# Value products and q sums in two 64-column halves, with reordered first loads and a final norm by pairs, in a three-layer float32 kernel

**Profiler page.** The page is one execution under the profiler, slowest core; times in us unless marked ns, Lnnn a source line. Parts: engine busy times, 40 slices in busy tenths (PEclk is TensorE's granted clock), DMA queues, the critical chain, the costliest instruction groups (busy, mean ns, idle before and its releaser), DMA issues.

```text
span 2371.3 us, 37663 instructions
## 1 busy us (share of the span) xinstructions
PE 2333.3 (98%) x13848; PEld 2060.3 (87%) x13848; DVE 1571.4 (66%) x1873; ACT 1176.7 (50%) x1561; POOL 133.4 (6%) x102
## 2 busy tenths in 40 slices
PE   7999999999999999999999999999999999999997
PEld 5888898888898888888888888888888888888886
DVE  6678868666668656688756566677655655555555
ACT  5445744366654444557555445444544544543542
POOL 0002203000004000000000000012000000000002
PEclk9999999999999999999999999999999999999999
DMA  5545455444445655455655555555655655655653
GB/s 204 186 162 171 166 170 192 153 160 148 155 152 178 211 187 165 164 178 175 200 190 185 190 187 185 186 187 178 204 188 185 191 191 181 192 192 180 193 189 115
DMA packets 116800, 424.81 MB, mean 179 GB/s; under 512 B 13183, under 2 KB 13463, under 8 KB 116680
## 3 DMA queue, kind: packets, MB, share of 16 engines
q1 hardware_dynamic: 113472, 413.19, 52.8%
q0 software_dynamic: 2112, 7.43, 0.9%
q10 hardware_dynamic: 1096, 2.49, 0.3%
HBM read 420.88 MB, written 2.18 MB: 178 GB/s over the span
## 4 chain that ended last, share of the span: by engine, by line
PE 95%; DVE 3%; ACT 1%; issue 1%; DMA 0%; ACTq 0%; DVEq 0%
PE GP L436 57%; PE GP L441 29%; PE OP L528 1%; PE GP L399 1%; PE GP L401 1%; PE GP L400 1%; PE PT L491 1%; PE LOG L512 1%; DVE WL L1080 1%; ACT WH L749 1%; PE PT L650 0%; DMA X<-x_dram 0%; PE LOG L564 0%; DVE S L1580 0%; ACT H L781 0%
## 5 line engine op out<-in xcount | busy, mean ns | idle before, releaser
L1080 DVE TENSOR_TENSOR WL<-RAW,WH 128x1024 fp32r<-128x1024 f32 x784 | 976.6, 1256 | 668.9 <-ACT WH L749 665.3
L749 ACT ACTIVATE WH<-RAW 128x1024 fp32r<-128x1024 f32 x784 | 822.5, 1058 | 941.3 <-PE GP L441 881.8
L436 PE MATMUL GP<-H,WH 128*128 128x512 f32 x4064 | 1036.7, 397 | 12.6 <-ACT WH L749 12.3
L436 PEld LDWEIGHTS GP<-H,WH 128*128 128x128 f32 x4064 | 736.0, 190 | 152.6 <-ACT WH L749 12.3
L441 PEld LDWEIGHTS GP<-H,WL 128*128 128x128 f32 x4064 | 557.5, 191 | 40.7
L441 PE MATMUL GP<-H,WL 128*128 128x256 f32 x4064 | 569.0, 283 | 0.0
L436 PE MATMUL GP<-G,WH 128*128 128x512 f32 x1792 | 448.8, 392 | 0.6 <-ACT WH L749 0.6
L436 PEld LDWEIGHTS GP<-G,WH 128*128 128x128 f32 x1792 | 322.4, 189 | 58.2 <-ACT WH L749 0.8
L441 PEld LDWEIGHTS GP<-G,WL 128*128 128x128 f32 x1792 | 244.5, 190 | 17.5
L441 PE MATMUL GP<-G,WL 128*128 128x256 f32 x1792 | 249.9, 282 | 0.0
L1102 DVE TENSOR_TENSOR S<-GP,LO 128x512 f32<-128x512 f32 (+1 forms) x145 | 99.1, 684 | 13.5 <-ACT LO L761 12.8
(11 more groups left out here) (226 smaller groups left out, 1241.7 us busy)
## 6 DMA issues: line engine op xcount, KB each, us to landing
RAW<-w_dram SPq DMA_DIRECT2D x784, 512.0 KB, 3.7
B<-bias_rows POOLq DMA_DIRECT2D x14, 512.0 KB, 4.5
X<-x_dram ACTq DMA_DIRECT2D x4, 512.0 KB, 10.0
y_dram<-S SPq DMA_DIRECT2D x4, 512.0 KB, 2.6
ONEHOT<-onehot_dram ACTq DMA_DIRECT2D x1, 148.5 KB
small<-small_dram ACTq DMA_DIRECT2D x1, 130.0 KB, 4.1
ident<-const_dram ACTq DMA_DIRECT2D x1, 64.0 KB
bias_rows<-ROWS_SB POOLq DMA_DIRECT2D x1, 48.0 KB, 1.9
```

Of the source, the lines that this page charges most:

```text
L436: pe.matmul(ps[:, n], wh[:, k, n * P:(n + 1) * P], R2[:, k0 + 4 * j + k], start=(j == 0 and k == 0), stop=False, skip_group_check=True)
L749: act.activation(WH[:, slot], RAW[:, slot], ACT.Copy).then_inc(hi_ready, 1)
L1080: dve.tensor_tensor(WL[:, slot], RAW[:, slot], WH[:, slot].bitcast(F32), ALU.subtract)\
```

**Timings so far.**

| what | value |
|---|---|
| time, median of 3 runs | 2367.77 us (2364.8 to 2368.01) |
| profiled execution, its own time | 2373.04 us, its span 2371.3 us |
| busy | PE 98%, PEld 87%, DVE 66%, ACT 50%, POOL 6% |
| chain that ended last | PE 95%, DVE 3%, ACT 1%, issue 1% |
| granted TensorE clock, mean | 0.993 of full speed |
| DMA | 424.81 MB, mean 179 GB/s |
| value products (L528) | 336 matmul records, each with a load of 128x128 |
| q sums (L589 and L650) | 32 and 64 matmul records, each with a load of 128x128 |

**Computes.**

```python
q = rms_norm(dq.reshape(B, T, 16, 64), q_gain)      # the sum over 64 of q*q: "q sums"
k = rms_norm(dk, k_gain)
...
p = jax.nn.softmax(logits, axis=-1)
o = jnp.einsum('bhqk,bkhd->bqhd', p, v)             # "value products"
...
x = x + jnp.square(jax.nn.relu(h @ w_mlp_up)) @ w_mlp_down
return rms_norm_2(x, final_g)                       # the final norm
```

**Modification.** A helper `by_halves` issues a matmul as two, each with 64 of the 128 weight columns, and so with 64 of the output partitions; the value products and both kinds of q sums use it. The three bias-table products write to three different partition ranges. The four loads of X move to the queue of the slabs, each ahead of its slab; the gain of the first norm is loaded by itself, the other parameters behind the tables. A small activation runs ahead of the first use, and 24 matmuls on constants run on TensorE before the first block. The squares of the first norm move behind the four slabs' splits, and the ticks of bias tables, transposes and key sums come two later. At the end the last squares are taken and summed by pairs of tiles, the final gain is applied tile by tile as tiles are finished, the final multiply is by the inverse root alone, and the output is stored in five pieces, the last two of two tiles.

```diff
+LAST = ((0, 4), (4, 4), (8, 4), (12, 2), (14, 2))
+WARM = 24
...
         def _(sp):
             for k in range(AHEAD):
+                sp.dma_start(X[:, 4 * k:4 * k + 4, :], x_in[:, 4 * k:4 * k + 4, :]).then_inc(x_in_sem[k], 16)
                 sp.dma_start(RAW[:, k, :], w_in[k]).then_inc(raw_full[k], 16)
...
-            for n in range(4):
+            for n, (t, k) in enumerate(LAST):
                 sp.wait_ge(out_ready, n + 1)
-                sp.dma_start(out[:, 4 * n:4 * n + 4, :], S[:, 16 + 4 * n:20 + 4 * n, :]).then_inc(out_done, 16)
-            sp.wait_ge(out_done, 64)
+                sp.dma_start(out[:, t:t + k, :], S[:, 16 + t:16 + t + k, :]).then_inc(out_done, 16)
+            sp.wait_ge(out_done, 16 * len(LAST))
...
+            def by_halves(o, w, r, start, stop):
+                for m in range(2):
+                    c = slice(HD * m, HD * m + HD)
+                    mm = pe.matmul(o[c], w[:, c], r, start=start, stop=stop, skip_group_check=True)
+                return mm
...
-                            mm = pe.matmul(OP[:, c:c + a.hd], pts[:, (pk + k) % 2, b * P:(b + 1) * P],
-                                           v_of(4 * chunk + h, kt), start=(c == 0 and kt == 0),
-                                           stop=(kt == qt), skip_group_check=True)
+                            mm = by_halves(OP[:, c:c + a.hd], pts[:, (pk + k) % 2, b * P:(b + 1) * P],
+                                           v_of(4 * chunk + h, kt), start=(c == 0 and kt == 0), stop=(kt == qt))
...
-                for k, o in enumerate((LOG[0:32, 0, 0:ROWS], LOG[0:32, 1, 0:ROWS], OP[0:32, 0:ROWS])):
+                for k, o in enumerate((LOG[0:32, 0, 0:ROWS], LOG[32:64, 1, 0:ROWS], OP[64:96, 0:ROWS])):
...
+            pe.wait_ge(consts_set, 1)
+            for _ in range(WARM):
+                pe.matmul(OP[:, 0:P], ones[:, :], ones[:, :], start=True, stop=True)
             gemm(H2, tiles=0)
-            pe.wait_ge(consts_set, 1)
-            ssq(0)
...
             def tick1(n):
-                if n == 2:
+                if n == 0:
+                    ssq(0)
+                if n == 4:
                     bias_tables()
...
-                            mm = pe.matmul(LOG[:, 1, c:c + 2], SQ1[:, t, qt * P:(qt + 1) * P], pair[:, :],
-                                           start=True, stop=True, skip_group_check=True)
+                            mm = by_halves(LOG[:, 1, c:c + 2], SQ1[:, t, qt * P:(qt + 1) * P], pair[:, :],
+                                           start=True, stop=True)
...
-                            mm = pe.matmul(PT[:, 0, c:c + 2], SQ2[:, t, qt * P:(qt + 1) * P], pair[:, :],
-                                           start=True, stop=True, skip_group_check=True)
+                            mm = by_halves(PT[:, 0, c:c + 2], SQ2[:, t, qt * P:(qt + 1) * P], pair[:, :],
+                                           start=True, stop=True)
...
-                if k == 2:
-                    pe.wait_ge(once["last_squares"], 1)
+                if k in (2, 4):
+                    pe.wait_ge(last_squares, k // 2)
...
-            act.dma_start(small[:, :], small_in_dram).then_inc(small_in, 16)
-            for n in range(4):
-                act.dma_start(X[:, 4 * n:4 * n + 4, :], x_in[:, 4 * n:4 * n + 4, :]).then_inc(x_in_sem[n], 16)
+            act.dma_start(small[:, 0:NT], small_in_dram[:, 0:NT]).then_inc(gain_in, 16)
+            act.wait_ge(consts_set, 1)
+            act.activation(gg[:, 0:1], ones[:, 0:1], ACT.Copy).then_inc(act_step, 1)
             act.dma_start(TABS[:, :], tables_in).then_inc(consts_in, 16)
...
+            act.dma_start(small[:, NT:], small_in_dram[:, NT:]).then_inc(small_in, 16)
+            act.wait_ge(gain_in, 16)
             for n in range(4):
-                t = slice(4 * n, 4 * n + 4)
                 h_hi("g_even", 4 * n, 4, (x_in_sem[n], 16))
                 splits(1)
-                act.activation(S[:, 16 + 4 * n:20 + 4 * n, :], X[:, t, :], ACT.Square).then_inc(sq0_ready, 1)
-            block_splits()
+            for n in range(4):
+                act.activation(S[:, 16 + 4 * n:20 + 4 * n, :], X[:, 4 * n:4 * n + 4, :], ACT.Square)\
+                   .then_inc(sq0_ready, 1)
+                if n % 2:
+                    splits(1)
+            splits(2)
+            leave_low(4)
...
-            blk.add(8)
-            act.wait_ge(psum_free, blk.value)
-            act.activation(LAST_SQ, X[:, 12:16, :], ACT.Square).then_inc(once["last_squares"], 1)
+            blk.add(6)
+            for t in (0, 2):
+                act.wait_ge(psum_free, blk.add())
+                act.activation(LAST_SQ[:, t:t + 2, :], X[:, 12 + t:14 + t, :], ACT.Square).then_inc(last_squares, 1)
...
-            dve.wait_ge(sq0_ready, 4)
             for k in (16, 24):
+                dve.wait_ge(sq0_ready, 2 * (k // 8) - 2)
                 step(dve.tensor_tensor(S[:, k:k + 4, :], S[:, k:k + 4, :], S[:, k + 4:k + 8, :], ALU.add))
+                if k == 16:
+                    splits(1)
...
+            def last_gain(t0):
+                for t in (t0, t0 + 1):
+                    ins = dve.tensor_scalar(S[:, 16 + t, :], X[:, t, :], col("g_final", t), None, ALU.mult)
+                return ins
             for b in range(8):
                 splits(min(4, n_subs - sub.base))
                 add_residual(2 * b)
+                if b:
+                    last_gain(2 * b - 2)
+            dve.wait_ge(psum_free, blk.value)
+            step(last_gain(14))
             token_norm(4)
-            for t in range(NT):
-                ins = dve.scalar_tensor_tensor(out=S[:, 16 + t, :], in0=X[:, t, :], scalar=col("g_final", t),
-                                               in1=rs[:, :], op0=ALU.mult, op1=ALU.mult)
-                if t % 4 == 3:
-                    ins.then_inc(out_ready, 1)
+            for t, k in LAST:
+                s = S[:, 16 + t:16 + t + k, :]
+                dve.tensor_tensor(s, s, rs_of(k), ALU.mult).then_inc(out_ready, 1)
```

More of the change, by code:

```diff
@@ L342, in build @@
         consts_in = sem("consts_in")
-        small_in, sq0_ready = sem("small_in"), sem("sq0_ready")
+        gain_in, small_in, sq0_ready = sem("gain_in"), sem("small_in"), sem("sq0_ready")
         x_in_sem = [sem(f"x_in{k}") for k in range(4)]
@@ L359, in build @@
         o_ready, ot_ready, ot_taken, gated = sem("o_ready"), sem("ot_ready"), sem("ot_taken"), sem("gated")
-        out_ready, out_done = sem("out_ready"), sem("out_done")
+        out_ready, out_done, last_squares = sem("out_ready"), sem("out_done"), sem("last_squares")
         mix_ready = sem("mix_ready")
@@ L372, in build @@
             "sp_ready", "lru_taken", "decays", "a_squared", "m2_ready", "mult_ready", "gelu_ready",
-            "lru_ready", "last_squares")}
+            "lru_ready")}
         block = ctx.enter_context(nc.Block())
@@ L570, in tick1 @@
             def tick1(n):
-                if n == 2:
+                if n == 0:
+                    ssq(0)
+                if n == 4:
                     bias_tables()
-                if n == 3:
+                if n == 5:
                     transposes([(EA, EB)[b // 2][:, (b % 2) * P:(b % 2 + 1) * P] for b in range(4)],
                                (psum_free, 1), once["va_transposed"], (once["va_taken"], 1))
-                if n == 5:
+                if n == 7:
                     pe.wait_ge(once["ksq1"], 1)
@@ L756, in block_splits, with leave_low @@
                 splits(subs, tick)
+                leave_low(subs)
+            def leave_low(subs):
                 act.wait_ge(subs_used, used.add(subs))
@@ L858, in _ @@
                .then_inc(consts_in, 16)
-            act.wait_ge(small_in, 16)
+            act.dma_start(small[:, NT:], small_in_dram[:, NT:]).then_inc(small_in, 16)
+            act.wait_ge(gain_in, 16)
             for n in range(4):
-                t = slice(4 * n, 4 * n + 4)
                 h_hi("g_even", 4 * n, 4, (x_in_sem[n], 16))
                 splits(1)
-                act.activation(S[:, 16 + 4 * n:20 + 4 * n, :], X[:, t, :], ACT.Square).then_inc(sq0_ready, 1)
-            block_splits()
+            for n in range(4):
[5 more added lines that the diff above has]
+            leave_low(4)
             token_root()
             def tick1(n):
-                if n == 2:
+                if n == 4:
                     act.wait_ge(psum_free, 1)
                     act.activation(KSQ1[0:HD, :], EA[0:HD, :], ACT.Square).then_inc(once["ksq1"], 1)
-                if n == 6:
+                if n == 8:
                     root(TF[:, 0:T], TF[:, T:])
@@ L981, in tick3 @@
                     lru_sigmoids(1, 1).then_inc(act_step, 1)
-                    act.wait_ge(act_step, 1)
+                    act.wait_ge(act_step, 2)
                     act.wait_ge(once["sp_ready"], 1)
@@ L1270, in _ @@
             step(dve.tensor_tensor(gg[:, 1:2], col("swa_q"), col("swa_k"), ALU.mult))
-            splits(4)
+            splits(2)
```

(9 more changed lines are left out.)

**After the run.** Change in run time: -0.87%.

| what | before | after |
|---|---|---|
| time, median | 2367.89 us | 2347.02 us |
| ratio after to before | | 0.9913, 95% interval 0.9901 to 0.9926 |
| span of the profiled execution | 2371.3 us | 2345.3 us |
| PE records | 13848 | 14328 |

The kernel is 20.9 us faster by the medians.

What follows compares the result with a forecast made beforehand. TensorE was taken to set the pace (95% of the chain of waits), with loads, ScalarE and VectorE holding only the ends; 11 + 9 + 3 = 23 us saved gives 2345 us, 8 in 10 between 2334 and 2359.

Steps and rivals of the forecast that it cites:

- 11 us for the products and q sums: Value products and q sums in halves: 11 us kept of 14, since VectorE's own attention work takes some back.
- 9 us for the start: Start: input first, early table load, squares behind the splits and bias tables in separate column groups save 9 us.
- 3 us for the end: End: squares by pairs, a final multiply without gain operand and a smaller last store save 3 us.
- 10 us of the sum before a discount: Value products: 336 records issued in halves save about 10 us, before 14 us with the q sums is cut to 11.
- the price of a pair of half records: Products and q sums: halves load and stream side by side, a pair costing about 68 ns, not 52.
- the 3 us that it took off for VectorE's attention work: Attention: 11 of the 14 us kept, because VectorE's own work there will take some back.
- expected 4 us: q sums: 96 records issued in halves save about 4 us.
- the 118 ns a record: q sums: a whole record costs 118 ns though it streams 2 columns, set by loading 128 weight columns.
- the input loads, issued ahead of the slabs: Start: first input tiles arrive 7.07 us after issue; input first, with early table load and moved squares, gives 8 to 9 us.
- 1 us for the tables on separate columns: Start: the bias tables in separate column groups give about 1 us more.
- The 0.4 us expected from a last store of half the size: End: the last store is half as large and saves about 0.4 us.
- The other side: Products and q sums: halves run serially at full price, 432 more records cost 46 us, giving 2402 us; slower 0.08.

**Why the prediction was right in its total and wrong in its parts.**

The forecast was 2345 us as a sum of 11 us for the products and q sums, 9 us for the start and 3 us for the end. The measured time is 2347.0 us, 20.9 us less than before. The total is right partly by luck, because two terms that missed made up for each other.

**Main cause.** The gain comes from the start and from the q sums. At the first mark that both kernels share behind the start, the index products of the first layer, the changed kernel is 10.6 us ahead (77.62 against 88.24 us). With the q sums issued whole again the changed kernel took 2355.5 us, ratio to before 0.9947 instead of 0.9913, so that the halves there are worth 8 us. By the stages of the traces the value products in halves are worth about 3 us, which the times alone do not tell from nothing, and the end 2.5 us. These add up to 24 us, between the 20.9 us of the medians and the 26.0 us of the two profiled executions, which differ in how often the clock fell.

**Value products: expected 10 us of the sum before a discount, found about 3.** The step that failed is the price of a pair of half records, put at 68 ns including the change of array shape. The two halves did overlap: half records with 64 streamed columns followed each other every 38 ns, which is less than half of the 105 ns of a whole one, so a pair took 76 ns. A burst of four products shrank from 0.84 to 0.61 us. But burst and the eight weight records behind it together shrank only from 2.74 to 2.65 us: 0.14 of the 0.23 us was given back where the array changes between 64-column tiles and its full shape, and counted so a pair costs 94 ns. The Trainium skill, page "TensorEngine Tiling (Array Packing)", section Key Properties, says that different tiles can load and multiply in parallel, and that a change of tiling mode drains the engine. The trace agrees with the first by the 38 ns; the 0.14 us fits the second, but no run here shows that it is a drain. In the third layer's attention, whose products stream 128 columns instead of 64, a burst even grew from 0.89 to 1.02 us, and the stage lost 2.0 us (132.4 to 134.4). With the products whole again the kernel had the ratio 0.9916 to before, against 0.9913 with them in halves, and a median 3.1 us longer; the stages of its trace give 2.7 us, with one fall of the clock taken off.

The forecast's own arithmetic also slipped here: at 68 ns a pair, 336 product records would save 12.4 us and 96 q-sum records 4.8 us, 17 us in all and not 14. And the 3 us that it took off for VectorE's attention work have no counterpart: TensorE's longest waits between the start and the end are the same in both traces (1.8, 1.5, 0.9 and 0.8 us).

**q sums: expected 4 us, found 8.** The gain from the records was sized well, although the 118 ns a record came from a burst whose last part the fall of the clock had lengthened. At full clock the whole burst of the first layer took 3.47 us (108 ns a record), in halves 1.96; in the second layer it is some 1.88 and 1.03; over five bursts 4.9 us. What the forecast did not have is the clock. Before, in the profiled execution, the granted clock went from 2.4 to 1.2 GHz in or behind four of the five bursts, down to 0.51 of full speed over one window of 5 us, with the array recorded as busy all the time; in the changed kernel behind one. With the q sums whole again it fell behind three, and one such fall cost 1.6 us: the slab behind took 4.48 instead of 2.90 us. Which burst it strikes differs from execution to execution, so this part moves by a few microseconds between runs of one kernel; over the eight kernels profiled, one execution each, it struck 7 of 10 bursts of whole q sums and 6 of 30 bursts in halves.

**Start: expected 9 us, found 10.6, for other reasons than were given.** The forecast named the input loads, issued ahead of the slabs, first. With only those loads put back the ratio was 0.9914 and the first common mark stood at 77.68 us, against 77.62 us in the changed kernel and 76.5 us in two kernels with the same start in whose traces the clock did not fall there: the loads are worth about 1 us by themselves. The first slab did start 1.8 us earlier with them, but the sum of squares for the norm was then still missing, and most of the time was spent waiting for it. The 24 warm-up matmuls are worth nothing by themselves for the same reason: without them the mark stood at 76.61 us. What counts is what TensorE had left to do when it had to wait. Putting back loads, parameter table, squares, early activation and warm-up together moved the mark to 83.04 us: the norm sum came 2.7 us later, and stood ahead of a slab of 2.8 us instead of behind it. Putting back only the ticks and partitions of the bias tables moved the mark to 81.98 us: the array then waited 3.40 us for the first norm, needed 2.3 instead of 0.8 us for the tables, and ran most of the next slab's first eight records at the low clock (3.40 instead of 2.11 us). The forecast had only 1 us for the tables on separate columns and nothing for the later ticks; together they are worth 4.4 us. Within the first half, the shares of the squares, of the early activation and of the smaller first parameter load were not separated.

**End: expected 3 us, found 2.5.** From the last block's end to the end of the span it was 18.5 us and is 16.0. The squares went from 1.06 to 0.64 us and their sum from 2.01 to 1.15, so that a half-size step took somewhat more than half the time: 1.3 us instead of the 1.5 expected. The final multiply went from 6.42 to 4.70 us, 1.7 instead of 1.4. The 0.4 us expected from a last store of half the size did not come: from the end of the multiply to the end of the span it was 3.1 us and is 3.5. What holds the stores there was not tested.

**The other side.** The case for slower, half records each at the price of a whole one (2402 us), did not occur: a half record took 31 to 38 ns in the first two layers and 64 ns in the third, against 105 to 118 ns for a whole one.

**What to carry to other kernels.**

Splitting a short float32 matmul by weight columns pays where a burst is long and streams very few columns; for a burst of four products the change of array shape took back more than half here, so price the slab behind the burst along with the burst. At the start of a kernel, first find the last thing that TensorE has to wait for and move work that is independent of it ahead of that wait; bringing data earlier for work that ends in the same wait gains little. Read the granted clock behind every burst of tiny matmuls: a busy array can still come out of it at half speed.

**What was not expected of the hardware.**

- The clock fell from 2.4 to 1.2 GHz in or behind bursts of 1.7 to 3.8 us of matmuls that stream two columns, with PE recorded busy in the burst and behind it; only the first burst of the second layer also had a wait ahead of it (1.76 us). With the sums in halves it still fell at some of the first two bursts (2.0 us, and 1.1 us behind that wait), and at none of the later ones (about 1.0 us). A fall costs 1.6 us here.
- A burst of four products in 64-column tiles is 0.23 us shorter than in the full array, but burst and next eight weight records together only 0.09 us (2.74 to 2.65).
- Two halves that stream 128 columns each came out slower than the whole product: 1.02 against 0.89 us for four products.
- Three table products on different partition ranges ran within 0.77 us; on the same range they took 2.3 and 3.0 us, in both cases with the clock falling in their last part (from 36.7 and 40.7 us).
